# A hybrid encoder layer on eight cores: mLSTM keys projected first, the head chains of both mixers moved beside other weight stages, weight buffers laid out anew

## The diff under test

The order of the stages becomes: mLSTM keys, mLSTM queries, attention values, attention keys and queries (now strictly alternating), output gate, merge gates, and so on. All tokens of x are loaded first, in pieces beside the weights, and the key tokens take the same room after the keys are done. The first four mLSTM key tiles hold 512 rows by 512 columns each, so that four banks of partial sums are built up in step with x's pieces; the other four are as before. The logs of the gates are computed in that stage. The four mLSTM head chains stand beside the attention values, keys and queries, one every 5 tiles; the eight attention pairs stand beside the output and merge gates, one every 2.5 tiles. Raw buffers: two more from the fifth query tile of the mLSTM on, eight in place of seven in the output and merge gates, eleven in place of ten around the mLSTM values, fourteen in place of fifteen in the feed-forward; five high buffers to the end, where the fifth was given up at the feed-forward before.

```diff
-T_NAV = 0
+T_MLK = 0
+T_MLQ = T_MLK + 8
+T_NAV = T_MLQ + 8
 T_NAK = T_NAV + 8
-T_MLQ = T_NAK + 16
-T_MLK = T_MLQ + 8
-T_MLO = T_MLK + 8
+T_MLO = T_NAK + 16
...
-NAK_TILES = [T_NAK + n for n in (0, 2, 4, 6, 8, 9, 10, 11)]
-NAQ_TILES = [T_NAK + n for n in (1, 3, 5, 7, 12, 13, 14, 15)]
-
-NA_AT = T_MLK + 2
-ML_AT = T_MLO + 1
-XT_STEP = 2
-ML_STEP = 8
+NAK_TILES = [T_NAK + 2 * n for n in range(8)]
+NAQ_TILES = [T_NAK + 2 * n + 1 for n in range(8)]
+
+K_BANKS = (0, 1, 2, 3, 6, 7, 6, 7)
+K_AT = [T_MLK + n for n in (3, 3, 4, 4, 5, 5, 6, 7)]
+NA_STEPS = [T_MLO + 2 + 5 * n // 2 for n in range(PAIRS + 3)]
+ML_AT = T_NAV + 1
+ML_STEP = 5
...
-RAW_SLOTS = [(0, 0, 0), (8, 0, 0), (16, 0, 0), (24, 0, 0), (72, T_MLO + 4, T_MLO), (80, T_MLO + 4, T_MLO),
-             (96, T_MLO + 4, T_MLO), (168, T_BNA, T_MLV), (152, T_BNA + 1, T_MLV), (160, T_BNA + 2, T_MLV, T_BNA + 2),
-             (32, T_OUT + 2, T_BML + 1), (127, T_OUT + 4, T_BML + 1), (160, T_FFN + 10, T_FFN), (144, T_FFN + 11, T_FFN),
-             (104, T_FFN + 12, T_FFN), (136, T_FFN + 13, T_FFN + 3)]
-HI_SLOTS = [(48, 0, 0), (56, 0, 0), (64, 0, 0), (88, T_MLO + 3, T_MLO), (104, T_MLO + 4, T_MLO, T_FFN - 1)]
+RAW_SLOTS = [(0, 0, 0), (8, 0, 0), (16, 0, 0), (24, 0, 0), (104, T_MLQ + 4, T_MLQ), (112, T_MLQ + 5, T_MLQ),
+             (72, T_MLO + 4, T_MLO), (80, T_MLO + 5, T_MLO), (152, T_MLV - 2, NA_STEPS[-1] + 2),
+             (160, T_MLV - 1, NA_STEPS[-1] + 2, T_BML + 3), (168, T_BNA + 2, T_MLV), (32, T_OUT + 2, T_BML + 1),
+             (144, T_FFN + 1, T_OUT + 3), (160, T_FFN + 10, T_FFN), (136, T_FFN + 13, T_FFN + 3)]
+HI_SLOTS = [(48, 0, 0), (56, 0, 0), (64, 0, 0), (88, T_MLO + 3, T_MLO), (96, T_MLO + 4, T_MLO)]
...
-            pool.wait_ge(s["w_hi_done"], 1)
-            pool.dma_start(x80_raw[:, :, :], xrunT_d).then_inc(s["x80_in"], 16)
...
-            for pr in range(PAIRS):
-                if pr >= 4:
-                    pool.wait_ge(s["s_read"], pr - 3)
-                pool.dma_start(full(bias[pr % 4]).rearrange("t h k -> t (h k)"), bias_d[pr]).then_inc(bias_in[pr % 4], 16)
+            pool.wait_ge(s["w_used"], T_MLK + 8)
+            for n in range(8):
+                pool.dma_start(xk_raw[:, 2 * n:2 * n + 2, :], xkey_d[:, 2 * n:2 * n + 2, :]).then_inc(xk_in[n], 16)
             pool.wait_ge(s["a_out"], 16)
-            pool.wait_ge(s["p_tr"], PAIRS)
+            pool.wait_ge(s["f_done"], 1)
             pool.dma_start(mlmask[:, :, :], mlmask_d).then_inc(s["par_in"], 16)
+            pool.wait_ge(s["xk_hi_done"], 8)
             for h in range(ML_H):
                 if h >= 2:
                     pool.wait_ge(s["a_done"], h - 1)
                 src = bass.AP(a_dram, h * 2 * S, [[0, T], [1, 2 * S]])
                 pool.dma_start(full(wml[h % 2]).rearrange("t d s -> t (d s)"), src).then_inc(wml_in[h % 2], 16)
-            pool.wait_ge(s["qk_ps"], ML_H)
+            pool.wait_ge(s["a_done"], ML_H)
+            for pr in range(PAIRS):
+                if pr >= 4:
+                    pool.wait_ge(s["s_read"], pr - 3)
+                pool.dma_start(full(bias[pr % 4]).rearrange("t h k -> t (h k)"), bias_d[pr]).then_inc(bias_in[pr % 4], 16)
+            pool.wait_ge(s["pv_ps"], PAIRS)
...
+            def k_quarters(n):
 
                 for q in range(4):
                     k, x_piece = 4 * n + q, q if n == 0 else 4 + q // 2
-                    w_hi, w_lo = (part(w, n, q, COLS, 0, COLS) for w in (whi, wlo))
-                    pe.wait_ge(s["xk_hi_done"], x_piece + 1)
+                    pe.wait_ge(s["xT_hi_done"], x_piece + 1)
                     pe.wait_ge(s["piece_hi_done"], k + 1)
-                    for t in range(2):
-                        mm(ps[:, 2 + t, :], xk_hi[:, k, t * P:(t + 1) * P], w_hi, start=k == 0)
-                    pe.wait_ge(s["xk_lo_done"], x_piece + 1)
-                    for t in range(2):
-                        mm(ps[:, 2 + t, :], xk_lo[:, k, t * P:(t + 1) * P], w_hi)
+                    for b in range(4):
+                        mm(ps[:, b, :], part(whi, n, q, COLS, b * P, P), xT_hi[:, k, :], start=k == 0)
+                    pe.wait_ge(s["xT_lo_done"], x_piece + 1)
+                    for b in range(4):
+                        mm(ps[:, b, :], part(whi, n, q, COLS, b * P, P), xT_lo[:, k, :])
                     pe.wait_ge(s["piece_lo_done"], k + 1)
-                    for t in range(2):
-                        last = mm(ps[:, 2 + t, :], xk_hi[:, k, t * P:(t + 1) * P], w_lo)
+                    for b in range(4):
+                        last = mm(ps[:, b, :], part(wlo, n, q, COLS, b * P, P), xT_hi[:, k, :])
+                last.then_inc(s["w_used"], 1)
...
+            def k_half(n):
+
+                pe.wait_ge(s["xT_lo_done"], 5 + n)
+                hi_ready(n)
+                for q in range(4):
+                    for b in range(4):
+                        w = part(whi, n, q, COLS, b * P, P)
+                        mm(ps[:, b, :], w, xT_hi[:, 4 * n + q, :])
+                        mm(ps[:, b, :], w, xT_lo[:, 4 * n + q, :])
+                lo_ready(n)
+                for q in range(4):
+                    for b in range(4):
+                        last = mm(ps[:, b, :], part(wlo, n, q, COLS, b * P, P), xT_hi[:, 4 * n + q, :], stop=4 * n + q == KB - 1)
                 last.then_inc(s["w_used"], 1)
...
-            put(T_MLQ, nq_transposes)
-            put(T_MLK - 1, gates)
-            put(T_MLK - 1, q_transposes)
-            put(T_MLK - 1, gate_sum)
-            put(T_MLK + 1, f_transposes)
-            put(T_MLK + 1.5, f_tokens)
-            for half in range(2 * NA_AT, 2 * T_MLO):
-                pr = half - 2 * NA_AT
+            for t in range(4):
+                put(T_MLK + max(t, 1), gates, t)
+            put(T_MLK + 3.5, gate_sum)
+            put(T_MLK + 6, f_transposes)
+            put(T_MLK + 7, f_tokens)
+            for c in range(2):
+                put(T_MLQ + 4 * c + 4, q_transposes, c)
+            put(T_MLO, nq_transposes)
+            for pr, n in enumerate(NA_STEPS):
                 if 0 <= pr - 3 < PAIRS:
-                    put(half / 2, na_values, pr - 3)
+                    put(n, na_values, pr - 3)
                 if 0 <= pr - 2 < PAIRS:
-                    put(half / 2, na_transposes, pr - 2)
+                    put(n, na_transposes, pr - 2)
                 if pr < PAIRS:
-                    put(half / 2, na_scores, pr)
+                    put(n, na_scores, pr)
...
+            for n in range(T_MLK, T_MLK + 4):
+                k_quarters(n) if n in IN_QUARTERS else k_half(n)
+                then(n)
+            for j in range(4, 8):
+                if j >= 6:
+                    pe.wait_ge(s["k_conv"], j - 1)
+                standing(T_MLK + j, ps[:, K_BANKS[j], :], xT_hi, xT_lo)
+                then(T_MLK + j)
+            pe.wait_ge(s["par_in"], PAR_DONE)
             for c in range(2):
-                for k4 in range(QT):
-                    n = T_NAV + 4 * c + k4
-                    if n in IN_QUARTERS:
-                        first_tiles(n)
-                        continue
-                    pe.wait_ge(s["xk_lo_done"], min(5 + k4, len(XK_PIECES)))
-                    outs = [(ps[:, 2 + 2 * c + t, :], slice(t * P, (t + 1) * P)) for t in range(2)]
-                    moving(n, outs, xk_hi, xk_lo, 4 * k4, 4, COLS, k4 == 0, k4 == 3)
-                    then(n)
-            pe.wait_ge(s["par_in"], PAR_DONE)
-            pe.wait_ge(s["x80_lo_done"], 1)
-            for n in range(T_NAK, T_MLQ):
-                if n in NAK_TILES:
-                    j = NAK_TILES.index(n)
-                    if j >= 2:
-                        pe.wait_ge(s["nk_done"], j - 1)
-                    standing(n, ps[:, 6 + j % 2, 0:KEYS], xk_hi, xk_lo)
-                else:
-                    c, k4 = divmod(NAQ_TILES.index(n), QT)
-                    moving(n, [(ps[0:T, c, :], all_t)], x80_hi, x80_lo, 4 * k4, 4, COLS, k4 == 0, k4 == 3)
-                then(n)
-            for c in range(2):
-                pe.wait_ge(s["nq_tok_done"], c + 1)
+                pe.wait_ge(s["k_conv"], 1 + c)
                 for k4 in range(QT):
                     n = T_MLQ + 4 * c + k4
                     pe.wait_ge(s["x96_lo_done"], k4 // 2 + 1)
                     moving(n, [(ps[0:T_Q, c, :], slice(0, T_Q))], x96_hi, x96_lo, 4 * k4, 4, COLS, k4 == 0, k4 == 3)
                     then(n)
-            for j in range(8):
-                pe.wait_ge(s["q_tok_done"], 2)
-                if j >= 2:
-                    pe.wait_ge(s["k_conv"], j - 1)
-                standing(T_MLK + j, ps[:, j % 2, :], xT_hi, xT_lo)
-                then(T_MLK + j)
             for c in range(2):
-                pe.wait_ge(s["k_conv"], 7 + c)
+                pe.wait_ge(s["q_tok_done"], 2) if c else pe.wait_ge(s["k_conv"], 8)
+                for k4 in range(QT):
+                    n = T_NAV + 4 * c + k4
+                    pe.wait_ge(s["xk_lo_done"], 2 * k4 + 2)
```

(154 more changed lines are left out.)

104 lines of the change are left out of this document (52 added, 52 removed).

## What the kernel has to compute

```python
hproj = x @ w_in                                  # 512 x 2048 by 2048 x 11280
na_qkv, ml_q, ml_k, ml_v, ml_o, ml_gates, merge_g = split(hproj)
y_na = neighborhood_attention(q, k, v, rpb)       # 16 heads x 64: scores + bias, softmax, values
# mLSTM, 4 heads x 256, both directions
q, k = split(silu(dwconv_centred(concat([q_pre, k_pre]), conv_w, conv_b)))
logf = log_sigmoid(fg);  b = cumsum(logf)
dlog = where(tri, b[t] - b[s] + li[s], -1e30)     # per head and direction
sqk  = (q @ k.T) * exp(dlog - m_t)
h    = sqk @ v / max(abs(sum(sqk)), exp(-m_t))
y_ml = layer_norm(h_fwd + h_bwd) * norm_w * sigmoid(o_pre)
mixed = g_na * (y_na @ w_branch_na) + g_ml * (y_ml @ w_branch_ml)
x = layer_norm(ALPHA * x + mixed @ w_out)
a = gelu(dwconv_centred(gate)) * val              # gate, val = split(x @ w_up), 2 x 5504 wide
x = layer_norm(ALPHA * x + a @ w_down)
```

## The kernel as it stood

| | |
|---|---|
| median, lowest and highest of 3 runs | 963.27, 954.06, 990.47 us |
| the profiled execution | 955.81 us, span of the slowest core 954.2 us |
| TensorE busy | 841.5 us (88%), mean granted clock 0.973 |
| VectorE, ScalarE busy | 542.5 us (57%), 463.3 us (49%) |
| bytes moved by one core | 278.73 MB, mean 292 GB/s |
| chain that ended last | TensorE 38%, DMA 29%, queue of SyncE 19%, VectorE 5% |

### Its profile

How to read it: one execution, slowest core, us unless ns; L and a number is a source line. 1 busy time by engine, 2 the same in 40 slices (tenths; PEclk the granted TensorE clock), 3 DMA queues, 4 the chain that set the end, 5 groups by cost and what they waited for, 6 DMA issues and landing times.

```text
span 954.2 us, 11801 instructions; the slowest of 8 cores (941.0 to 954.2 us)
## 1 busy us (share of the span) xinstructions
PE 841.5 (88%) x4067; PEld 528.7 (55%) x4067; DVE 542.5 (57%) x589; ACT 463.3 (49%) x486; POOL 30.9 (3%) x62
## 2 busy tenths in 40 slices
PE   6998989999999999889999969998787688787785
PEld 4787965777765555589756645444333234243252
DVE  4645676476568989787799866414224233234132
ACT  4644665435657888775676645413314223223131
POOL 0210000010000001010000000000000000000000
PEclk9899999999999999999999979999999998999998
DMA  9879689143169999999699999999999999999993
GB/s 245 270 258 318 240 288 299 66 124 109 51 214 343 325 336 342 348 338 326 247 320 340 341 347 338 340 336 347 340 345 343 336 344 342 341 335 344 328 348 144
DMA packets 44121, 278.73 MB, mean 292 GB/s; under 512 B 5436, under 2 KB 6524, under 8 KB 13392
## 3 DMA queue, kind: packets, MB, share of 16 engines
q1 hardware_dynamic: 39600, 263.73, 81.6%
q0 software_dynamic: 4464, 14.25, 4.9%
HBM read 277.39 MB, written 0.54 MB: 291 GB/s over the span
## 4 chain that ended last, share of the span: by engine, by line
PE 38%; DMA 29%; SPq 19%; DVE 5%; issue 5%; ACT 4%; ACTq 0%; DVEq 0%
PE ps L1180 37%; DMA raw<-w 29%; SPq L399 18%; DVE wlo L782 3%; ACT whi L447 3%; PE ps L1183 1%; SPq L396 1%; ACT wml L584 0%; SPq L384 0%; ACT L584 0%; ACT yT L771 0%; DVE st L1012 0%; DVE mixed L998 0%; DVE wml L909 0%; DVE x L1010 0%
## 5 line engine op out<-in xcount | busy, mean ns | idle before, releaser
L782 DVE TENSOR_TENSOR wlo<-raw,whi 128x2048 fp32r<-128x2048 f32 (+2 forms) x170 | 372.4, 2201 | 197.0 <-ACT whi L447 195.3
L447 ACT ACTIVATE whi<-raw 128x2048 fp32r<-128x2048 f32 (+2 forms) x170 | 312.0, 1842 | 231.6 <-DMA raw<-w 218.2
L1180 PE MATMUL ps<-raw,h_prod 128*64 128x512 f32 x344 | 84.5, 610 | 31.4 <-DMA raw<-w 31.4
L1180 PE MATMUL ps<-whi,x1T_hi 128*80 128x512 f32 (+1 forms) x176 | 74.2, 421 | 26.2 <-ACT whi L447 24.0
L1180 PE MATMUL ps<-whi,x_hi 128*80 128x512 f32 (+1 forms) x224 | 90.2, 403 | 6.2 <-ACT whi L447 6.2
L1180 PE MATMUL ps<-whi,x_lo 128*80 128x512 f32 (+1 forms) x224 | 88.0, 393 | 0.0
L1180 PE MATMUL ps<-raw,x_own 128*64 128x512 f32 (+1 forms) x352 | 80.1, 590 | 3.6 <-DMA raw<-w 3.6
L1180 PE MATMUL ps<-whi,x1T_lo 128*80 128x512 f32 (+1 forms) x176 | 72.9, 414 | 0.0
L1180 PEld LDWEIGHTS ps<-raw,h_prod 128*64 128x64 f32 x344 | 24.9, 137 | 81.4 <-issue 80.8
L1180 PE MATMUL ps<-wlo,x_hi 128*80 128x512 f32 (+1 forms) x224 | 61.5, 396 | 8.7 <-DVE wlo L782 8.6
L1180 PEld LDWEIGHTS ps<-whi,x1T_hi 128*80 128x80 f32 x176 | 28.2, 160 | 51.6 <-issue 40.6
(11 more groups left out here) (238 smaller groups left out, 1202.5 us busy)
## 6 DMA issues: line engine op xcount, KB each, us to landing
raw<-w SPq DMA_DIRECT2D x239, 1024.0 KB, 18.1
raw<-w SPq DMA_DIRECT2D x8, 768.0 KB, 30.9
raw<-w SPq DMA_DIRECT2D x16, 256.0 KB, 10.5
xT_raw<-xT POOLq DMA_DIRECT2D x8, 512.0 KB, 11.3
x_tok<-xtok POOLq DMA_DIRECT2D x16, 256.0 KB, 9.2
bias<-bias POOLq DMA_DIRECT2D x8, 160.0 KB, 4.4
wml<-a_dram POOLq DMA_DIRECT2D x4, 320.0 KB, 6.9
xk_raw<-xkey SPq DMA_DIRECT2D x2, 512.0 KB, 12.4
```

What stands on the lines that cost most here:

```text
L447: copy = lambda o, i, **kw: nc.scalar.activation(o, i, ACT.Copy, **kw)
L782: return tt(o, i, high.bitcast(F32), ALU.subtract)
L1180: return nc.tensor.matmul(o, a, b, start=start, stop=stop, skip_group_check=True)
```

## On the chip

The kernel now needs 3.0% more time.

| | before | after |
|---|---|---|
| median, lowest, highest | 958.66, 951.35, 990.47 us (4 runs) | 984.41, 983.66, 987.94 us (4 runs) |
| ratio after / before | | 1.0302, 95% interval 1.0213 to 1.0391 |
| span of the slowest core | 954.2 us | 982.2 us |
| TensorE, VectorE, ScalarE busy | 841.5, 542.5, 463.3 us | 847.3, 542.1, 455.2 us |
| mean granted clock of the slowest core | 0.973 | 0.956 |

The account below looks back on a forecast made before the run. From the merge gates on, weight transfer was taken to bound the core, so an earlier stream start counts. Savings from idle, work, waiting tiles and a buffer, less new waits, summed to about 21 us off 955 us: predicted 936 us, 921 to 954.

Parts of the forecast that it names:

- 5 us in the opening: Opening mLSTM key stage: TensorE idles 6.4 of 18 us; with 12 matmuls a piece most goes, 5 us.
- 7 us in the stretches behind it: Idle before the keys (5.5 of 78 us) partly goes, 3 us, and some idle of the stretches between, 4 us.
- 3 us of work saved: TensorE-bound part: mLSTM chains replace attention pairs; fewer transposes and value products win about 3 us.
- 2 us of new waiting, at the queries: mLSTM queries: a new wait costs 2 us, as buffers must be refilled while key tokens load.
- an output gate that starts 13 to 16 us earlier: Output gate: starts some 13 to 16 us earlier, with two more tiles waiting, worth up to 6 us.
- The look at the opening as matmuls against transfers: Opening mLSTM keys: 12 matmuls a piece take about 2.7 us, against 1.8 us for 0.5 MB of loads.
- The strongest counter-case of the forecast (970 us): Lower opening clock, starved queries and VectorE's splits slowed in the merge gates give all back: 970 us; slower by over 2%: 0.07.
- The terms for the later stages: Output and merge gates: two more waiting tiles give up to 6 us, of which added TensorE work takes half.
- close to the stream's pace: Merge gates: TensorE, with slightly more work beside its 2.7 us a tile, nears the weight stream's pace, about 3.1 us a tile.
- The added buffer around the mLSTM values: Around the mLSTM values, where DMA falls to 0.65 for 24 us: an added buffer gives up to 3 us.
- The reasoning from the TensorE-bound stage and its full buffers: mLSTM keys before, 192 to 264 us: TensorE always busy, DMA at 0.31 with buffers full; the change puts this stage first.

## Review

### Why the prediction was wrong

The prediction said 936 us (921 to 954), faster, by a sum of about 21 us (which from its 955 us would give 934, not 936); the kernel took 984.41 us, 3% slower.

**The main cause.** TensorE stood still for 29.3 us in the stage that was moved to the front, in three waits set by the order of the engines' lists: 12.4 us for the split of the gate weights, 13.5 us for the scans of the forget gates, 3.4 us for a bank whose reader came late. These are the waits of the slowest core. Runs of the changed kernel show that they are the cause. With the gate products alone issued one tile later it took 975.84 us, 8.6 less; with the forget-gate transposes alone moved behind the first query tile 968.45 us, 16.0 less; with both, and two convolutions one tile earlier, 956.36 us, 28.1 less, which is the time of the kernel before (ratio 1.0018, interval 0.9998 to 1.0038). The stream of weights could not bridge the waits: with every buffer full the core moved 1 GB/s over 120 to 144 us, and its queue waited up to 27.5 us for TensorE to free a buffer. And nothing behind the stage made them good: by the end of the stages ahead of the output gate the changed kernel was 24.1 us late, and its end was 28 us late.

**The step that failed: new waits inside the moved stage, put at nothing.** The forecast added up idle time that would go, 5 us in the opening and 7 us in the stretches behind it, and 3 us of work saved, and set against it only 2 us of new waiting, at the queries. For the stage of the mLSTM keys itself it had no such term, as TensorE had been busy there for 72 of 72 us; that term measured 29.3 us. So in place of an output gate that starts 13 to 16 us earlier, it started 24.1 us later. The look at the opening as matmuls against transfers was right; TensorE was busy for 20.5 of the first 24 us, against 15.4 before. What it did not ask is what the moved stage brings with it. The gates' weights, their logs and scans, and the convolutions were spread over more stages in the kernel before. In the new order they stand within eight tiles, and each engine takes its list in turn. A split of 0.4 us then costs 12.4 us, because it stands behind the copy of a weight tile that starts at 39 us; its own operand had landed at 16.3 us. The chain of the forget gates can't start its last part before the convolution of the seventh key tile, which stands ahead of it in VectorE's list, and TensorE's transposes stood right behind that same tile: the wait was as long as what stood ahead and the chain, 13.5 to 13.6 us on seven cores and 15.2 us on the eighth. By the Trainium skill (PSUM — Partial Sum Buffer, Engine vs sequencer instructions), the queues of ScalarE, VectorE and GpSimd are strict first-in, first-out. The timeline agrees for ScalarE and VectorE: the gate weights' copy starts at 40.89 us, right behind the one that began at 39.08 us, and the second half of their split at 43.30 us, right behind the split that began at 41.09 us.

**The clock.** After the wait of 12.4 us TensorE worked on at a granted clock of 0.50 (the level of 1.2 GHz) for 4.6 us, with matmuls starting 0.43 us apart instead of 0.23, and after the wait of 13.5 us for 5.8 us. From 103.0 us, 1.4 us after the wait for the bank, the clock was 0.50 for 3.4 us. Rows of the changed kernel, granted clock, DMA share and GB/s last:

```profile
43.90:48.40 4.50, 4.50 (x11) 1.69 (x12) 1.97 (x1) 1.91 (x1) 0.00 (x0) 0.50 0.16 67
103.00:107.00 4.00, 4.00 (x12) 3.13 (x11) 2.13 (x3) 2.15 (x3) 0.00 (x0) 0.57 0.00 0
128.00:133.80 5.80, 5.80 (x20) 4.72 (x21) 2.40 (x2) 0.00 (x0) 0.50 (x1) 0.50 0.01 3
```

By the distances of 0.43 and 0.23 us a little under half of these 13.8 us is lost, some 6 us by estimate. The Trainium skill (TensorE: Matmul & The Clock Gate, Part 1: The HAM clock gate) says that the slow clock is the default and that activity releases it. The trace agrees: the clock was 0.50 where TensorE had stood, and 1.00 again after the 4.6 and 5.8 us of work. The strongest counter-case of the forecast (970 us) had a lower clock in the opening as a part; it came, but as a consequence of the waits: with the gate products one tile later the stretch of 24 to 48 us ran at 1.00 instead of 0.72.

**The term for the query stage was too small.** Forecast were 2 us of new waiting; the stage took 9.5 us more (36.3 us instead of 26.8). The stage now moves the 2 MB of key tokens besides its weights, after a stage in which the buffers could not run ahead; over 143 to 178 us TensorE was busy for 25.7 of 35 us, at a DMA share of 0.94. On the slowest core TensorE waited 7.7 us for weights in it and 1.7 us for query tokens. With the three waits gone the stage still took 35.8 us, for another reason: on the slowest core no wait for weights is left in it, but 5.2 us for the scans and 2.9 us for their copied columns, 8.1 of the 9.0 us. So the refilling of the buffers, which the forecast gave as the reason, cost time only where the stage ahead had been held up.

**The terms for the later stages had the wrong sign.** The prediction let the output and merge gates give 3 us back through two waiting tiles. They took 1.6 and 5.0 us longer. With the three waits gone as well, the kernel was 4.6 us ahead of the kernel before when the output gate began, and 3.2 us behind when the merge gates ended. The merge gates had been bound by the transfers (DMA share 1.00, TensorE waiting 8.7 us for weights). With the attention pairs beside the gates TensorE binds: it is busy for 101.3 us there instead of 95.7, waits 4.8 us for operands that are not weights, transposed probabilities and divided scores above all, and the DMA share falls to 0.90. The forecast had seen this work come "close to the stream's pace"; it went past it. To take away a wait of 3.4 us ahead of that stage, for the query columns, moved the end by nothing that the intervals show (959.18 us, ratio 1.001), and to spread the pairs over more tiles cost 5 us more, 964.17 us. The 146 of 176 us that the counter-case gave to VectorE's splits of weights are all of VectorE's work in that stretch; the splits take 107. The added buffer around the mLSTM values, forecast at up to 3 us, gave nothing: from the end of the merge gates to the last split of the feed-forward's input it is 159.1 us in the kernel before, 160.0 us in the changed one and 159.1 us with the waits gone. So the forecast would have missed without the three waits too, at 956 us instead of 936.

**What held.** The stage of attention values became shorter without the start of the kernel in front of it (43.7 us instead of 60.3), and with the waits gone keys and values together took 155.5 us instead of 168.3. The reasoning from the TensorE-bound stage and its full buffers was sound; a stage bound by TensorE with full buffers has nothing that could hide a wait, and most of the waiting went to the end.

**Open.** How much of the 5 us in the merge gates is TensorE's added work and how much its waits for the pairs' chains was not separated: no run left the pairs out. Nor did a run take the 8.1 us of waits out of the query stage. That the pairs at every 3 tiles cost 5 us because two buffers were handed over later is read from the trace (one wait of the weight queue of 12.1 us, nothing moved over 388 to 393 us); no run moved these buffers alone.

### What to carry to other kernels

When a stage moves to the front, list what its side work needs and where that stands in every engine's list: a wait is as long as everything ahead of the producer in its own list, the landing of the next weight tile included, and not as long as the producer. In a stage bound by one engine with all buffers full, such a wait goes to the end for the most part: here 28 us of time for 29.3 us of waits and some 6 us of slow clock. A transfer hole seen in one stage is worth only what the stages behind can keep; look for which engine binds them once the work has moved there.

### What was not expected of the hardware

Two groups of cores showed the opening wait at two lengths: cores 0, 2, 5 and 6 waited 12.3 to 12.9 us for the gate weights, cores 1, 3, 4 and 7 7.4 to 8.4 us, and the spans differ in the same way (979.7 to 982.2 us against 971.2 to 976.8 us). All cores issue the same loads; yet the copy of weight tile 3 starts at 34.7 to 36.5 us on the second group and at 38.8 to 39.4 us on the first. That this difference is what reaches the end was not shown by a run of its own: in the kernel before the spans also differ, by 13 us and in other groups (941.0 to 954.2 us).
